# Weighting and summing the indexer's heads: from VectorE operations to matmuls with diagonal weights

## The chip, the cores and the metric

One Trainium2 chip, eight NeuronCores in two dies of four. Each core works on one of the eight sequences of the batch with the same program. The metric is the device time of the slowest core in microseconds; a kernel's time is the median of its runs.

## The reference

One decoder layer over x of shape (8, 2048, 1024). The part that matters here is the indexer that picks the keys of the sparse attention:

```python
logits = jnp.einsum("bqhd,bsd->bqhs", qib, ki).astype(jnp.float32)
score = jnp.einsum("bqh,bqhs->bqs", wib.astype(jnp.float32),
                   jax.nn.relu(logits)) * idx_scale
score = jnp.where(causal[None], score, -jnp.inf)
_, sel = lax.top_k(score, k_sel)
```

There are 8 index heads of 64 dimensions, and k_sel is 256. Each query then runs softmax attention (8 heads of 64, 2 key heads) over its selected keys. Around it stand an input projection, a short gated convolution, two gated branch projections, an output projection, two LayerNorms and a feed-forward block of width 4096.

## The kernel before

All operations go through a small tracker (class Tracker). It appends each operation to its engine's queue in program order and puts waits on semaphores in front of it. So each engine works strictly in the order in which the program emits, and a wait holds everything behind it on that engine. PSUM has eight banks of 2 KB per partition. PsumPool hands them out in rotation: get() takes the bank that was handed out longest ago and isn't held; with hold=True it is skipped until release().

The stages in order: x is loaded, transposed and projected (indexer keys, head weights wi, indexer queries, q, k, V). Then comes the attention, in four chunks of 512 queries (m = 0 to 3), each made of four tiles of 128 queries (i = 0 to 15). topk_chunk(m) computes scores, thresholds and masks of a chunk; attn_chunk(m) its attention. Both are generators, and run_interleaved takes steps of them in turn: topk_chunk(0) alone; then one step of attn_chunk(m) and 3, 2 and 2 steps of topk_chunk(m+1) for m = 0, 1, 2; then attn_chunk(3) with the convolution. Branches, output projection and feed-forward follow.

topk_chunk has three parts. The scores: for each tile i of at least 2, and each key chunk of up to 512 of its 128(i+1) keys, eight heads. Per head a matmul of 64 rows (line 601; even heads use partitions 0 to 63, odd ones 64 to 127) goes to a fresh bank. For six heads ScalarE takes the relu (611) and VectorE multiplies with the head's weight per query and adds to the f32 score in SBUF (613 for head 0, 616 for the others). For heads 3 and 6 VectorE does relu and weight in one operation (606) and adds in a second (608). A step ends after each key chunk. The triangle is added at a tile's end (621). Then the search: maximum and minimum of each tile's scores (646, 647), ten rounds of a Sign with a count on ScalarE (670) and small operations on GpSimd. Then the masks (708, transposes 723, copies 727).

attn_chunk goes over 8 heads. Each head holds one accumulator bank, and for each key block of 128 it issues a 64-row matmul (756), a matmul that adds the mask with the identity as weights (759), an exp on ScalarE (762) and, two blocks later, the matmul with V (746). A step ends every four key blocks. A head ends with the last V matmuls, a reciprocal (777) and a multiply (780) on VectorE, and the release of its bank.

Of the kernel before, what the change touches and what calls it, by code (L numbers as in the profile page):

```python
# [7 lines left out]
F32 = mybir.dt.float32  # L8
BF16 = mybir.dt.bfloat16
ALU = mybir.AluOpType  # L10
# [13 lines left out]
NIT = 10  # L24
NEG = -1.0e30
MASKNEG = -30000.0
DVE_RELU_HEADS = (3, 6)

C_B, C_C, C_U, C_Q, C_K, C_V, C_QI, C_KI, C_WI, C_GA, C_GB = 0, 512, 1024, 1536, 2048, 2176, 2304, 2816, 2880, 2888, 3912

# [309 lines left out]
def _build_body(nc, T, dbg, debug, stop_after):  # L340
# [35 lines left out]
    AR = Arena(nc, int(nc.sbuf_bytes_remaining) - 1024)  # L376
    PS = PsumPool(nc)
# [16 lines left out]
    ident = AR.alloc("ident", [128], BF16)  # L394
    tri = AR.alloc("tri", [128], BF16)
    negtri = AR.alloc("negtri", [128], F32)
# [18 lines left out]
    for tt in range(NT):  # L415
# [6 lines left out]
        for c in range(NCH):  # L422
# [3 lines left out]
                 inc=(c == NCH - 1))  # L426
# [29 lines left out]
    wi = AR.alloc("wi", [NT, 8], F32)  # L456
    for tt in range(NT):
        b = PS.get()
        p = PS.f32(b)[:, 0:72]
        for c in range(NCH):  # L460
# [3 lines left out]
                 reads=[l, r], writes=[p], inc=(c == NCH - 1))  # L464
# [9 lines left out]
                                              op0=ALU.subtract, op1=ALU.mult), reads=[pk, mv], writes=[kn])  # L474
        T.op("dve", lambda e: e.tensor_tensor(out=kn, in0=kn, in1=ikg, op=ALU.mult), reads=[kn, ikg], writes=[kn])
        T.op("dve", lambda e: e.tensor_tensor(out=kn2[:, 0:64], in0=kn, in1=ikb, op=ALU.add),
             reads=[kn, ikb], writes=[kn2[:, 0:64]])
        T.op("dve", lambda e: e.tensor_copy(out=kn2[:, 64:128], in_=kn2[:, 0:64]), reads=[kn2[:, 0:64]],
             writes=[kn2[:, 64:128]])
# [17 lines left out]
    for j in range(4):  # L497
        proj_feat(w_qi, j * 128, None,
                  lambda m, p, j=j: evac_copy(qiT[:, j, m * 512:(m + 1) * 512], p))
# [9 lines left out]
    for j in range(4):  # L509
        proj_feat(w_q, j * 128, None,  # L510
                  lambda m, p, j=j: evac_copy(qT[:, j, m * 512:(m + 1) * 512], p))
    AR.release("w_q")
    kT2 = AR.alloc("kT2", [2, S], BF16)
    for g in range(2):
        proj_feat(w_k[g], 0, None,
                  lambda m, p, g=g: evac_copy(kT2[:, g, m * 512:(m + 1) * 512], p))
# [8 lines left out]
    for tt in range(NT):  # L525
        b = PS.get()
        p = PS.f32(b)[:, 0:128]
        for c in range(NCH):
# [3 lines left out]
                 reads=[l, r], writes=[p], inc=(c == NCH - 1))  # L532
# [15 lines left out]
    if debug:  # L548
# [17 lines left out]
         reads=[negtri], writes=[negtri_b])  # L566
    scores = [AR.alloc("score%d" % i, [S], F32) for i in range(4)]
    maskbs = [AR.alloc("maskb%d" % i, [S], BF16) for i in range(2)]
    rtmps = [AR.alloc("rtmp%d" % i, [512], F32) for i in range(4)]
    ptiles = [AR.alloc("ptile%d" % i, [512], BF16) for i in range(5)]  # L570
    rcs = [AR.alloc("rc%d" % i, [512], F32) for i in range(2)]
    ctr = {"rtmp": 0, "ptile": 0, "rc": 0, "maskb": 0, "junk": 0}
# [9 lines left out]
    def topk_chunk(m):  # L582
# [4 lines left out]
        col = {i: c for c, i in enumerate(sel)}  # L587
        for i in sel:
            N = 128 * (i + 1)
            score = scores[col[i]]  # L590
            for kc in range((N + 511) // 512):
                k0 = kc * 512
                n = min(512, N - k0)
                sc = score[:, k0:k0 + n]
                for h in range(8):
                    e2 = h % 2
                    b = PS.get()
                    p = PS.f32(b)[:, 0:n]
                    l = qiT[64 * e2:64 * e2 + 64, h // 2, i * 128:(i + 1) * 128]
                    r = kiT2[64 * e2:64 * e2 + 64, k0:k0 + n]  # L600
                    T.op("pe", lambda e: e.matmul(out=p, lhsT=l, rhs=r, start=True, stop=True),  # L601
                         reads=[l, r], writes=[p])
                    tv = ring(rtmps, "rtmp")[:, 0:n]
                    wsc = wi[:, i, h:h + 1]
                    if h in DVE_RELU_HEADS:
                        T.op("dve", lambda e: e.tensor_scalar(out=tv, in0=p, scalar1=0.0, scalar2=wsc, op0=ALU.max,  # L606
                                                              op1=ALU.mult), reads=[p, wsc], writes=[tv])
                        T.op("dve", lambda e: e.tensor_tensor(out=sc, in0=sc, in1=tv, op=ALU.add), reads=[sc, tv],  # L608
                             writes=[sc])
                        continue  # L610
                    T.op("act", lambda e: e.activation(out=tv, in_=p, func=AF.Relu), reads=[p], writes=[tv])  # L611
                    if h == 0:
                        T.op("dve", lambda e: e.tensor_scalar(out=sc, in0=tv, scalar1=wsc, scalar2=None,
                                                              op0=ALU.mult), reads=[tv, wsc], writes=[sc])
                    else:
                        T.op("dve", lambda e: e.scalar_tensor_tensor(out=sc, in0=tv, scalar=wsc, in1=sc,  # L616
                                                                     op0=ALU.mult, op1=ALU.add),
                             reads=[tv, wsc, sc], writes=[sc])
                yield
            dg = score[:, 128 * i:128 * (i + 1)]  # L620
            T.op("dve", lambda e: e.tensor_tensor(out=dg, in0=dg, in1=negtri, op=ALU.add),
                 reads=[dg, negtri], writes=[dg])
        taus = {}
        if nb:
            half = (nb + 1) // 2
# [2 lines left out]
            for gi, grp in enumerate(groups):  # L628
# [10 lines left out]
                for lc_, i in enumerate(grp):  # L639
                    c = col[i]  # L640
                    N = 128 * (i + 1)
# [10 lines left out]
                                                             op1=ALU.subtract), reads=[R, lo], writes=[nmid])  # L652
                for lc_ in range(ng):
# [4 lines left out]
                                                          op0=ALU.mult), reads=[pow2, rc_], writes=[o1])  # L658
                    T.op("dve", lambda e: e.tensor_scalar(out=o2, in0=pow2[:, NIT:2 * NIT], scalar1=rc_, scalar2=None,  # L659
                                                          op0=ALU.mult), reads=[pow2, rc_], writes=[o2])  # L660
            for k in range(NIT):
                for st_ in sts:
                    for lc_, i in enumerate(st_["grp"]):
                        c = col[i]
                        N = 128 * (i + 1)
# [29 lines left out]
        for i in tiles:  # L695
            N = 128 * (i + 1)
# [109 lines left out]
    for m in range(3):  # L806
        run_interleaved(attn_chunk(m), topk_chunk(m + 1), 1, [3, 2, 2][m])
    for n_ in (["junk0", "junk1", "negtri_b", "qiT", "kiT2", "wi"] + ["score%d" % i for i in range(4)]
               + ["maskb%d" % i for i in range(2)] + ["rtmp%d" % i for i in range(4)]):
        AR.release(n_)  # L810
    xT = AR.alloc("xT", [NCH, S], BF16)
    T.dma("sp", xT, xT_scr, "xTsp", reads=["xT_scr"], writes=[xT])
# [349 lines left out]
```

How the kernel before makes its waits and increments, by code:

```python
    def _wait(self, E, deps):  # L162
        for k, (sem, val, own) in deps.items():
            if E.seen.get(k, 0) >= val:
                continue
            if own in self.engs:
                P = self.engs[own]
                if P.sem is sem:
                    assert val <= P.count, "wait on future inc (%s waits %s)" % (E.name, own)
            elif own.startswith("dma:"):
                val = self.dma_sems_by_id[k][1]
            E.eng.wait_ge(sem, val)
            E.seen[k] = val
            self.nwaits += 1
# [33 lines left out]
    def dma(self, qname, out, in_, skey, reads=(), writes=(), chain=False):  # L208
        E = self.engs[qname]
        rkeys = self._allkeys(list(reads))
        wkeys = self._allkeys(list(writes))
        deps = self._deps(qname, rkeys, wkeys, True)
        self._wait(E, deps)
        if skey not in self.dma_sems:
            self.dma_sems[skey] = [self._newsem("dma"), 0]
            self.dma_sems_by_id[id(self.dma_sems[skey][0])] = self.dma_sems[skey]
        rec = self.dma_sems[skey]
        if (not chain) and rec[1] > 0 and E.seen.get(id(rec[0]), 0) < rec[1]:
            E.eng.wait_ge(rec[0], rec[1])
            E.seen[id(rec[0])] = rec[1]
            self.nwaits += 1
        rec[1] += 16
        E.eng.dma_start(out=out, in_=in_).then_inc(rec[0], 16)
        self.ninst += 1
        tk = (rec[0], rec[1], "dma:" + str(skey))
        self._update(rkeys, wkeys, tk)
```

## Time and profile before

| | us |
|---|---|
| median of 3 runs | 2063.71 |
| lowest | 2060.21 |
| highest | 2188.53 |
| the profiled execution, its own time | 2059.0 |
| its span on the slowest core (core 0) | 2057.6 |
| spans of the eight cores | 2028.4 to 2057.6 |
| busy: TensorE, VectorE, ScalarE, GpSimd | 1362.1, 820.6, 743.2, 206.5 |

The span runs from the first to the last instruction. A share of busy time over the whole span is an average over stages of different kinds, so the trace is read by stage. In the trace PE is TensorE, PEld its weight loads, DVE VectorE, ACT ScalarE, POOL GpSimd; L601 is line 601 of the kernel. The granted clock (PEclk) is a share of full speed, 1.00 or 0.50 at an instant.

### The profile page before, as it was taken

The page shows a single profiled execution, that of the slowest core. Times are in us where ns is not written, and L with a number is a line of the kernel's source. Part 1 is how long each engine was busy: PE and PEld are TensorE (multiplying, and loading weights), DVE is VectorE, ACT ScalarE, POOL GpSimd, SP SyncE. Part 2 cuts the span into 40 slices and gives each one's busy share as a digit, 9 for nine tenths or more (in the row PEclk, how much of TensorE's full clock was granted, in tenths as well). Part 3 has the DMA queues.
Part 4 walks back from the last instruction along what each step waited for, and adds up shares of the span by engine and source line. Part 5 has one row for each costly group of instructions (what it writes and reads, how often), then busy time and mean ns, then how long its engine had stood idle before and what let it go on. Part 6 is the DMA issues. An engine that isn't in the chain of part 4 may idle for free.

```text
span 2057.6 us, 20576 instructions; the slowest of 8 cores (2028.4 to 2057.6 us)
## 1 busy us (share of the span) xinstructions
PE 1362.1 (66%) x5600; PEld 535.4 (26%) x5704; DVE 820.6 (40%) x1342; ACT 743.2 (36%) x1364; POOL 206.5 (10%) x515
## 2 busy tenths in 40 slices
PE   2268233254446454459988899695562998999997
PEld 1134110011102111011222244242221443444443
DVE  1423458268714888022132352122661232232414
ACT  2111443744486454983333212121453312122221
POOL 0000210300020000120000002122331101000000
PEclk9999555555555555555689899897986999999999
DMA  7212000000000000024000500207947908467351
GB/s 167 106 21 16 1 1 0 1 1 0 1 0 1 1 1 1 0 46 98 0 1 0 75 8 1 41 1 145 223 162 151 158 32 154 82 125 111 96 79 41
DMA packets 69006, 110.47 MB, mean 54 GB/s; under 512 B 9632, under 2 KB 51744, under 8 KB 68640
## 3 DMA queue, kind: packets, MB, share of 16 engines
q0 software_dynamic: 55216, 56.51, 19.3%
q1 hardware_dynamic: 13680, 52.66, 7.5%
q8 instruction: 49, 0.80, 0.2%
q14 instruction: 61, 0.50, 0.1%
HBM read 144.70 MB, written 20.97 MB: 81 GB/s over the span
## 4 chain that ended last, share of the span: by engine, by line
PE 48%; DVE 20%; issue 12%; DMA 9%; ACT 8%; POOL 1%; DVEq 1%; ACTq 0%; SPq 0%; POOLq 0%; another core or an unknown queue 0%
PE psum L1096 11%; PE psum L1070 9%; PE psum L899 5%; ACT arena L670 5%; PE psum L822 5%; DMA arena<-w_up 4%; DVE arena L777 4%; PE psum L746 3%; DMA arena<-x 3%; PE psum L442 3%; PE psum L756 3%; PE psum L759 3%; DVE arena L616 3%; PE psum L910 3%; DVE arena L606 2%
## 5 line engine op out<-in xcount | busy, mean ns | idle before, releaser
L746 PE MATMUL psum<-arena 128*128 128x512 bf16 (+3 forms) x319 | 150.8, 492 | 184.8 <-ACT arena L762 157.0
L1070 PE MATMUL psum<-arena 128*128 128x512 bf16 x1003 | 228.5, 388 | 44.6 <-DMA arena<-w_up 43.6
L762 ACT ACTIVATE arena<-psum 128x512 bf16<-128x512 f32 (+1 forms) x320 | 163.5, 533 | 212.6 <-PE psum L759 208.1
L1096 PE MATMUL psum<-arena 128*128 128x512 bf16 x1004 | 220.6, 379 | 1.1
L777 DVE RECIPROCAL arena<-psum 64x512 f32<-64x512 f32 x32 | 107.4, 3355 | 242.1 <-PE psum L746 241.7
L670 ACT ACTIVATE arena<-arena 128x384 bf16<-128x384 f32 (+13 forms) x140 | 182.3, 1303 | 57.5 <-DVE arena L659 24.3
L756 PE MATMUL psum<-arena 64*128 64x512 bf16 (+1 forms) x320 | 154.8, 484 | 38.8 <-DVE arena L780 21.1
L601 PE MATMUL psum<-arena 64*128 64x512 bf16 (+3 forms) x304 | 86.1, 537 | 139.8 <-DVE arena L606 74.4
L611 ACT ACTIVATE arena<-psum 128x512 f32<-128x512 f32 (+3 forms) x228 | 118.3, 545 | 161.7 <-PE psum L601 76.4
L1070 PEld LDWEIGHTS psum<-arena 128*128 128x128 bf16 x1024 | 101.8, 100 | 170.5 <-issue 55.0
L759 PE MATMUL psum<-arena 128*128 128x512 bf16 (+3 forms) x298 | 143.5, 482 | 0.0
L616 DVE SCALAR_TENSOR_TENSOR arena<-arena 128x512 f32<-128x512 f32 (+3 forms) x190 | 130.1, 685 | 26.7 <-DVE arena L608 9.5
L1073 ACT ACTIVATE arena<-psum 128x512 bf16<-128x512 f32 x128 | 75.7, 596 | 179.1 <-PE psum L1070 173.7
L1075 DVE TENSOR_TENSOR arena<-arena 128x512 bf16<-128x512 bf16 x128 | 53.9, 425 | 201.5 <-ACT arena L1073 201.1
L1096 PEld LDWEIGHTS psum<-arena 128*128 128x128 bf16 x1024 | 100.2, 98 | 120.8
L899 PE MATMUL psum<-arena 128*128 128x512 bf16 x500 | 118.3, 387 | 17.4 <-DMA arena<-w_in 16.7
L822 PE MATMUL psum<-arena 128*128 128x512 bf16 x374 | 97.4, 415 | 20.9 <-DVE arena L780 19.8
L390 ACT ACTIVATE arena<-arena 128x1 f32<-128x1 f32 x48 | 9.7, 203 | 270.6 <-DVE arena L388 270.6
L912 DVE TENSOR_TENSOR arena<-psum,arena 128x512 f32<-128x512 f32 x64 | 44.3, 692 | 139.8 <-PE psum L910 133.4
L901 ACT ACTIVATE arena<-psum 128x512 f32<-128x512 f32 x64 | 38.1, 597 | 144.0 <-PE psum L899 137.1
L746 PEld LDWEIGHTS psum<-arena 128*128 128x128 bf16 x320 | 34.3, 112 | 210.6 <-issue 209.6
L1004 PE MATMUL psum<-arena 128*128 128x512 bf16 x249 | 68.5, 432 | 24.0 <-DMA arena<-w_o 23.4
(102 smaller groups left out, 1402.7 us busy)
## 6 DMA issues: line engine op xcount, KB each, us to landing
arena<-w_up POOLq DMA_DIRECT2D x32, 1024.0 KB, 9.9
arena<-x SPq DMA_DIRECT2D x32, 512.0 KB, 4.5
arena<-w_in POOLq DMA_DIRECT2D x9, 1024.0 KB, 18.0
arena<-w_down POOLq DMA_DIRECT2D x8, 1024.0 KB, 54.1
h_scr<-arena SPq DMA_DIRECT2D x16, 512.0 KB, 4.1
arena<-h_scr SPq DMA_DIRECT2D x16, 512.0 KB, 13.8
out<-arena SPq DMA_DIRECT2D x16, 512.0 KB, 2.6
xT_scr<-arena SPq DMA_DIRECT2D x1, 4096.0 KB, 13.1
```

What stands on the lines that cost most here:

```text
L611: T.op("act", lambda e: e.activation(out=tv, in_=p, func=AF.Relu), reads=[p], writes=[tv])
L616: T.op("dve", lambda e: e.scalar_tensor_tensor(out=sc, in0=tv, scalar=wsc, in1=sc, op0=ALU.mult, op1=ALU.add), reads=[tv, wsc, sc], writes ...
L670: T.op("act", lambda e: e.activation(out=jn, in_=sN, func=AF.Sign, bias=mc, scale=1.0, accum_out=ck), reads=[sN, mc], writes=[jn, ck])
L746: T.op("pe", lambda e: e.matmul(out=ao_, lhsT=va_, rhs=pv_, start=(j_ == 0), stop=(j_ == jmax)), reads=[va_, pv_], writes=[ao_], inc=(j_ = ...
L756: T.op("pe", lambda e: e.matmul(out=p, lhsT=l, rhs=r, start=True, stop=False), reads=[l, r], writes=[p], inc=False)
L759: T.op("pe", lambda e: e.matmul(out=p, lhsT=ident, rhs=mt, start=False, stop=True), reads=[ident, mt], writes=[p])
L762: T.op("act", lambda e: e.activation(out=pv, in_=p, func=AF.Exp, scale=0.125), reads=[p], writes=[pv])
L777: T.op("dve", lambda e: e.reciprocal(out=rcv, in_=den), reads=[den], writes=[rcv])
L822: T.op("pe", lambda e: e.matmul(out=p, lhsT=l, rhs=r, start=(c == 0), stop=(c == NCH - 1)), reads=[l, r], writes=[p], inc=(c == NCH - 1))
L899: T.op("pe", lambda e: e.matmul(out=p, lhsT=l, rhs=r, start=(c == 0), stop=(c == NCH - 1)), reads=[l, r], writes=[p], inc=(c == NCH - 1))
L1070: T.op("pe", lambda e: e.matmul(out=p, lhsT=l, rhs=r, start=(c == 0), stop=(c == NCH - 1)), reads=[l, r], writes=[p], inc=(c == NCH - 1))
L1096: T.op("pe", lambda e: e.matmul(out=p, lhsT=l, rhs=rr, start=(f == 0), stop=(f == NF - 1)), reads=[l, rr], writes=[p], inc=(f == NF - 1))
```

## The change

The weighting and the sum over heads go to TensorE. For each query tile VectorE builds eight 128x128 bf16 matrices dw: the identity with its rows scaled by the head's weight of that query. Per key chunk one more PSUM bank is held as accumulator. ScalarE takes the relu of all eight heads, now into bf16 (six buffers instead of four f32 ones), and a matmul with dw as weights and the relu as moving operand accumulates it. These matmuls are emitted two heads behind the scores. At the end of a chunk VectorE copies the accumulator to the score tile; over the last 128 columns of a tile the copy is an addition of the triangle. Only the last accumulation raises a semaphore.

```diff
-DVE_RELU_HEADS = (3, 6)
...
-    rtmps = [AR.alloc("rtmp%d" % i, [512], F32) for i in range(4)]
+    rtmps = [AR.alloc("rtmp%d" % i, [512], BF16) for i in range(6)]
+    dws = [AR.alloc("dw%d" % i, [8, 128], BF16) for i in range(4)]
...
+            for h in range(8):
+                dwt = dws[c_][:, h, :]
+                wsc = wi[:, i, h:h + 1]
+                T.op("dve", lambda e: e.tensor_scalar(out=dwt, in0=ident, scalar1=wsc, scalar2=None, op0=ALU.mult),
+                     reads=[ident, wsc], writes=[dwt])
             for kc in range((N + 511) // 512):
                 k0 = kc * 512
                 n = min(512, N - k0)
                 sc = score[:, k0:k0 + n]
+                sb_ = PS.get(hold=True)
+                sacc = PS.f32(sb_)[:, 0:n]
+                pendq = []
+
+                def emit_acc(it):
+                    tv_, h_ = it
+                    dw_ = dws[c_][:, h_, :]
+                    T.op("pe", lambda e: e.matmul(out=sacc, lhsT=dw_, rhs=tv_, start=(h_ == 0), stop=(h_ == 7)),
+                         reads=[dw_, tv_], writes=[sacc], inc=(h_ == 7))
                 for h in range(8):
...
-                    if h in DVE_RELU_HEADS:
-                        T.op("dve", lambda e: e.tensor_scalar(out=tv, in0=p, scalar1=0.0, scalar2=wsc, op0=ALU.max,
-                                                              op1=ALU.mult), reads=[p, wsc], writes=[tv])
-                        T.op("dve", lambda e: e.tensor_tensor(out=sc, in0=sc, in1=tv, op=ALU.add), reads=[sc, tv],
-                             writes=[sc])
-                        continue
                     T.op("act", lambda e: e.activation(out=tv, in_=p, func=AF.Relu), reads=[p], writes=[tv])
-                    if h == 0:
-                        T.op("dve", lambda e: e.tensor_scalar(out=sc, in0=tv, scalar1=wsc, scalar2=None,
-                                                              op0=ALU.mult), reads=[tv, wsc], writes=[sc])
-                    else:
-                        T.op("dve", lambda e: e.scalar_tensor_tensor(out=sc, in0=tv, scalar=wsc, in1=sc,
-                                                                     op0=ALU.mult, op1=ALU.add),
-                             reads=[tv, wsc, sc], writes=[sc])
+                    pendq.append((tv, h))
+                    if len(pendq) > 2:
+                        emit_acc(pendq.pop(0))
+                while pendq:
+                    emit_acc(pendq.pop(0))
+                if k0 + n == N:
+                    nd = n - 128
+                    if nd > 0:
+                        T.op("dve", lambda e: e.tensor_copy(out=sc[:, 0:nd], in_=sacc[:, 0:nd]), reads=[sacc],
+                             writes=[sc[:, 0:nd]])
+                    T.op("dve", lambda e: e.tensor_tensor(out=sc[:, nd:n], in0=sacc[:, nd:n], in1=negtri, op=ALU.add),
+                         reads=[sacc, negtri], writes=[sc[:, nd:n]])
+                else:
+                    T.op("dve", lambda e: e.tensor_copy(out=sc, in_=sacc), reads=[sacc], writes=[sc])
+                PS.release(sb_)
                 yield
-            dg = score[:, 128 * i:128 * (i + 1)]
-            T.op("dve", lambda e: e.tensor_tensor(out=dg, in0=dg, in1=negtri, op=ALU.add),
-                 reads=[dg, negtri], writes=[dg])
```

## Rows read from the trace of the kernel before

**Rows 1.** Busy time in the four score stretches: window, length, engines with instruction counts, clock

```profile
211.14:232.39 21.25, 5.52 (x16) 1.53 (x16) 15.89 (x38) 8.27 (x25) 0.00 (x0) 0.60 0.00 1
275.31:338.80 63.49, 24.70 (x84) 7.58 (x84) 52.87 (x87) 26.54 (x56) 0.00 (x0) 0.50 0.00 1
433.36:535.59 102.23, 46.67 (x145) 13.00 (x147) 84.57 (x129) 44.70 (x89) 0.00 (x0) 0.52 0.00 1
660.14:796.60 136.46, 67.93 (x200) 17.70 (x203) 112.37 (x170) 62.41 (x122) 0.00 (x0) 0.53 0.00 1
```

**Rows 2.** Groups by shape, 205 to 800 us: busy us, mean ns, idle before

```profile
L616 DVE SCALAR_TENSOR_TENSOR arena<-arena 128x512 f32<-128x512 f32 x140 | 105.2, 751 | 19.0 <-DVE arena L608 6.9 <-DVE arena L616 1.6 <-DVE arena L613 1.4
L611 ACT ACTIVATE arena<-psum 128x512 f32<-128x512 f32 x168 | 95.6, 599 | 121.2 <-PE psum L601 64.6 <-DVE arena L608 28.2 <-DVE arena L616 11.2
...
L611 ACT ACTIVATE arena<-psum 128x384 f32<-128x384 f32 x24 | 11.2, 493 | 12.0 <-DVE arena L608 5.4 <-PE psum L601 2.9 <-DVE arena L616 2.2
```

**Rows 3.** Timeline of VectorE: head 0 of two consecutive key chunks

```profile
308.07 0.48 DVE L613 TENSOR_SCALAR arena<-arena 128x512 f32<-128x512 f32 x1
...
315.80 0.42 DVE L613 TENSOR_SCALAR arena<-arena 128x384 f32<-128x384 f32 x1
```

**Rows 4.** Waits, 180 to 900 us: total us, times, longest

```profile
PE psum L601 <- DVE arena L606: 74.4, 40, 2.7
```

**Rows 5.** Timelines of VectorE and of TensorE behind the last score stretch

```profile
796.18 0.29 DVE L621 TENSOR_TENSOR arena<-arena 128x128 f32<-128x128 f32 x1
...
796.60 1.89 DVE L646 TENSOR_REDUCE arena<-arena 128x1 f32<-128x1664 f32 x1
...
830.40 0.59 PE L746 MATMUL psum<-arena 128*128 128x512 bf16 x1 [20.58 <-ACT arena L762]
```

**Rows 6.** A copy out of PSUM (groups by line) and a scaling of one tile (timeline)

```profile
L453 DVE CAST arena<-psum 128x512 bf16<-128x512 f32 x5 | 3.5, 692 | 13.8 <-PE psum L442 13.8
...
216.49 0.22 DVE L565 TENSOR_SCALAR arena<-arena 128x128 bf16<-128x128 f32 x1
```

**Rows 7.** Timeline, all engines: handoffs between TensorE and ScalarE

```profile
740.18 1.57 ACT L762 ACTIVATE arena<-psum 128x512 bf16<-128x512 f32 x3
...
740.91 0.59 PE L746 MATMUL psum<-arena 128*128 128x512 bf16 x1 [0.85 <-ACT arena L762]
...
742.94 2.36 PE L601 MATMUL psum<-arena 64*128 64x512 bf16 x9
...
743.75 2.74 ACT L611 ACTIVATE arena<-psum 128x512 f32<-128x512 f32 x5 [0.48 <-DVE arena L616]
```

**Rows 8.** Timeline of TensorE where attention runs alone

```profile
930.09 0.61 PE L759 MATMUL psum<-arena 128*128 128x512 bf16 x1
930.49 0.63 PE L746 MATMUL psum<-arena 128*128 128x512 bf16 x1
931.05 0.61 PE L756 MATMUL psum<-arena 64*128 64x512 bf16 x1
931.59 0.61 PE L759 MATMUL psum<-arena 128*128 128x512 bf16 x1
...
938.59 0.50 PE L756 MATMUL psum<-arena 64*128 64x384 bf16 x1
939.02 0.50 PE L759 MATMUL psum<-arena 128*128 128x384 bf16 x1
```

**Rows 9.** Timeline, all engines: the end of a head inside a score stretch

```profile
296.83 3.36 DVE L777 RECIPROCAL arena<-psum 64x512 f32<-64x512 f32 x1
...
301.20 2.24 PE L601 MATMUL psum<-arena 64*128 64x256 bf16 x11 [11.92 <-DVE arena L780]
...
302.26 0.35 DVE L613 TENSOR_SCALAR arena<-arena 128x256 f32<-128x256 f32 x1 [1.21 <-ACT arena L611]
```

**Rows 10.** Busy time where attention runs alone, columns as in rows 1

```profile
930.00:940.00 10.00, 10.00 (x22) 1.65 (x21) 0.00 (x0) 3.91 (x7) 0.00 (x0) 0.50 1.05 220
...
1000.00:1010.00 10.00, 9.96 (x24) 1.90 (x22) 2.52 (x1) 3.85 (x8) 0.00 (x0) 0.50 0.00 0
```

**Rows 11.** Timeline of TensorE at the higher clock

```profile
642.65 0.39 PE L756 MATMUL psum<-arena 64*128 64x512 bf16 x1 [0.26 <-issue]
...
642.97 0.39 PE L759 MATMUL psum<-arena 128*128 128x512 bf16 x1
...
643.29 0.39 PE L756 MATMUL psum<-arena 64*128 64x512 bf16 x1
```

More of the change, by code:

```diff
@@ L589, in topk_chunk @@
             N = 128 * (i + 1)
-            score = scores[col[i]]
+            c_ = col[i]
+            score = scores[c_]
+            for h in range(8):
[3 more added lines that the diff above has]
+                     reads=[ident, wsc], writes=[dwt])
             for kc in range((N + 511) // 512):
@@ L603, in topk_chunk @@
                     tv = ring(rtmps, "rtmp")[:, 0:n]
-                    wsc = wi[:, i, h:h + 1]
-                    if h in DVE_RELU_HEADS:
-                        T.op("dve", lambda e: e.tensor_scalar(out=tv, in0=p, scalar1=0.0, scalar2=wsc, op0=ALU.max,
-                                                              op1=ALU.mult), reads=[p, wsc], writes=[tv])
-                        T.op("dve", lambda e: e.tensor_tensor(out=sc, in0=sc, in1=tv, op=ALU.add), reads=[sc, tv],
-                             writes=[sc])
-                        continue
-                    T.op("act", lambda e: e.activation(out=tv, in_=p, func=AF.Relu), reads=[p], writes=[tv])
-                    if h == 0:
-                        T.op("dve", lambda e: e.tensor_scalar(out=sc, in0=tv, scalar1=wsc, scalar2=None,
-                                                              op0=ALU.mult), reads=[tv, wsc], writes=[sc])
-                    else:
-                        T.op("dve", lambda e: e.scalar_tensor_tensor(out=sc, in0=tv, scalar=wsc, in1=sc,
-                                                                     op0=ALU.mult, op1=ALU.add),
-                             reads=[tv, wsc, sc], writes=[sc])
+                    T.op("act", lambda e: e.activation(out=tv, in_=p, func=AF.Relu), reads=[p], writes=[tv])
+                    pendq.append((tv, h))
[13 more added lines that the diff above has]
+                PS.release(sb_)
                 yield
-            dg = score[:, 128 * i:128 * (i + 1)]
-            T.op("dve", lambda e: e.tensor_tensor(out=dg, in0=dg, in1=negtri, op=ALU.add),
-                 reads=[dg, negtri], writes=[dg])
         taus = {}
@@ L808, in _build_body @@
     for n_ in (["junk0", "junk1", "negtri_b", "qiT", "kiT2", "wi"] + ["score%d" % i for i in range(4)]
-               + ["maskb%d" % i for i in range(2)] + ["rtmp%d" % i for i in range(4)]):
+               + ["maskb%d" % i for i in range(2)] + ["rtmp%d" % i for i in range(6)] + ["dw%d" % i for i in range(4)]):
         AR.release(n_)
```

## The prediction

> **What bounds the kernel now.** I looked first at where the edit lies: the indexer's scores, which are computed in four stretches. The table of busy time per stretch [rows 1] covers each from its first score matmul (in the first one the score work proper begins some 5 us later) to the reduction that follows the last score operation: 21.3, 63.5, 102.2 and 136.5 us. In the last three VectorE is busy 83%, 83% and 82%, TensorE 39 to 50%, ScalarE 42 to 46%, and TensorE's granted clock is 0.50 to 0.53, the lower of its two levels (1.2 and 2.4 GHz). VectorE is the bound there. The groups by shape [rows 2] show why: a scalar_tensor_tensor over 128x512 f32 takes 751 ns, 140 times. A full key chunk (512 keys, eight heads) goes by on VectorE in 7.73 us: from 308.07 to 315.80 [rows 3]. The waits say the same from the other side: TensorE waits for the VectorE head operation that frees a PSUM bank [rows 4]. So the attention matmuls between the chunks cost nothing now; they run under VectorE's backlog.
>
> Behind a stretch nothing starts early: the first reduction follows the last score operation on VectorE [rows 5], and the threshold search needs those reductions. TensorE's next attention steps then wait 20.58 us for ScalarE [rows 5]. So I let the end of a stretch move the rest of the kernel one for one, and the search, the rest of attention and all later stages keep their times.
>
> **What the change removes.** All VectorE work of the eight heads: 7.1 us or so busy per full chunk. What VectorE keeps is one copy out of PSUM (692 ns for 128x512 [rows 6]), the triangle add, and eight 128x128 scalings per query tile, 112 in all. Such a scaling of one f32 tile took 0.22 us [rows 6], so a whole tile's eight take under 2 us and start right behind the previous copy; the first accumulation needs only the first of them, about when it could start anyway. I count them at nothing, 3 us for all 14 tiles if that cover fails. ScalarE takes over two relus per chunk: 76 more at up to 599 ns [rows 2], some 45 us in all. A run of five takes 2.74 us [rows 7], so eight need 4.4 us of a chunk; that is hidden only while a chunk lasts clearly longer.
>
> **What it adds: the price of the new matmuls.** The new order on TensorE is score 0, 1, 2, then accumulate 0, score 3, accumulate 1 and so on, and three accumulations at the end. Scores use 64 rows of the array, accumulations all 128. Neither the accumulation nor the alternation exists in the trace. The nearest rows are attention steps, which alternate a 64-row matmul (L756), a 128-row mask matmul (L759) and a 128-row PV matmul (L746) [rows 8]: 128 after 128 starts 0.40 us later, 64 after 128 0.56 us, 128 after 64 0.54 us, all at 512 columns. So an accumulation costs between 0.40 and 0.56 us; it can't be below that, since nothing else leaves TensorE's queue. I take the alternating values, because that is the order written: 1.10 us for each head. Today two scores of neighbouring heads lie in different halves of the array and overlap (nine in 2.36 us [rows 7]); of that only heads 0 and 1 are left.
>
> A full chunk, step by step. Score 0 starts; its relu starts 0.81 us later (742.94 to 743.75 [rows 7]); what waits for ScalarE starts 0.73 us after ScalarE did (740.18 to 740.91 [rows 7]). So accumulate 0 starts at 1.54. Five pairs of 1.10 bring accumulate 5 to 7.04; score 7 was at 6.50, so its relu and accumulate 7 come at 6.50 + 1.54 = 8.04. The next score follows 0.5 later: **8.54 us on TensorE, against 7.73 on VectorE before.** ScalarE's 4.4 fits under it.
>
> In the three stretches there are 27 full chunks: 27 x 8.54 = 230.6 us. Each stretch has also one chunk of 384, 256 and 128 keys. Such a chunk's path holds about 13 matmul streams, each 0.11 us shorter per 128 columns (0.54 to 0.43 [rows 8]), and two relus (599 against 493 ns [rows 2]): 1.64 us less per 128 keys, so 6.9, 5.3 and 3.6, 15.8 per stretch, 47.4 for three.
>
> What was hidden now counts. Attention inside the stretches amounts to 28.5 full key blocks (2.5, 9 and 17, a diagonal step of 512, 384, 256 and 128 columns as 2.5) of three matmuls, 1.50 us each [rows 8]: 42.8 us. At the five head ends inside, the bank of the finished head is the next one handed out, to the new accumulator, whose first matmul waits for reciprocal and multiply: queued behind a copy, they end some 6 us after the last PV, where accumulate 0 could have started after 2.3, so 3.7 each, 18.5 us (today VectorE itself loses 4.2 us and a restart each time: 296.83 to 301.20, then 302.26 [rows 9]). After a chunk the accumulator's bank is the next one handed out. A following chunk hides that, because its first accumulation is 1.5 us away; an attention step starts with that very bank and waits for the copy, 0.81 + 0.69 + 0.1 - 0.55 = 1.05 us, six times: 6.3. A last copy per stretch ends 1.2 us behind: 3.6.
>
> Sum: 230.6 + 47.4 + 42.8 + 18.5 + 6.3 + 3.6 = 349 us, against 63.5 + 102.2 + 136.5 = 302: **47 us longer.** The first stretch stays as it is: its relus start when the V tiles are done, about 216.3 (the f32 scaling of rows 6 stands right behind them), 0.8 us into a chunk; 6.9 + 8.54 us and 1.2 for the copy then end at 232.1, where it ends today at 232.4.
>
> The same sort of sum for the kernel before (27 x 7.73, narrow chunks at about 17 per stretch, as that of 256 keys took 5.8, from 302.26 to 308.07 [rows 3, 9], five head ends at 5.4) gives 287 of 302 us, 5% short, as small waits are left out. 5% of 349 is 17 us; I add a fifth of it, 4 us, and keep the whole for the upper end. The profiled execution took 2059.0 us, so 2110; its median run is 2063.7, 5 us higher, and the forecast for a median is **2114 us**, +2.4%.
>
> **The clock, the one thing that could turn this round.** At 2.4 GHz everything above shrinks. What the trace shows for dense work of this kind speaks against it: from 930 us attention runs alone, TensorE is busy 100% of the slice, and the granted clock stays at 0.50 [rows 10], and so it does at 1000 us. One matmul in three is 64-row there; in the new chunks it is one in two, with waits besides. The Trainium skill, "TensorE: Matmul & The Clock Gate", section "Why this matters for your kernels", says that TensorE kept busy without a break is released to the full clock. The 930 us row does not agree; by the rule the time would be that of rival A.
>
> **Rival A: the clock rises (0.08).** At 2.4 GHz a 64-row and a 128-row matmul of 512 columns alternate at 0.32 us (642.65, 642.97, 643.29 [rows 11]). Relus start 0.24 us sooner, so accumulate 0 at 1.30, accumulate 5 at 4.50, accumulate 7 at 4.18 + 1.30 = 5.48, the chunk 5.8 us: 27 x 2.74 = 74 us less, some 8 for narrow chunks, attention at two thirds 15. That is 97 us, so 2017, faster than before by over 2%. With the high clock in half of the stretches the change would be worth nothing. For it: more matmuls per microsecond than now, and 0.53 instead of 0.50 in today's longest stretch shows that short lifts occur. Against it: rows 10. Partial lifts, ending between 2050 and 2090, get 0.10.
>
> **Rival B: the switch between 64 and 128 rows costs nothing (0.18).** If weights were loaded under the running matmul, a pair would take twice 0.40 us. Then accumulate 5 is at 5.54, accumulate 7 at 5.14 + 1.54 = 6.68, the chunk 7.2: 36 us less for full chunks, 4 for narrow ones, so 2074, no change to speak of. For it: 128 after 128 does start after 0.40. Against it: each switch in rows 8, without exception. The Trainium skill has this as a rule, in the same page's "Step-by-step: what each phase is for": weight loads are pulled ahead of matmuls in flight when their row groups don't conflict or they go to the background buffer. The trace agrees only between matmuls of equal rows.
>
> **Rival C: more handoffs than I count (0.06).** Two banks held leaves six in rotation, and each accumulation adds a wait on ScalarE in front of everything that TensorE has queued. At 1 us more per chunk, 2141 and above. Against it: in steady alternation a relu is done 0.6 us or more before its turn.
>
> That VectorE stays the bound can't be: its load per chunk falls to a tenth.
>
> **How the numbers follow.** The forecast case, 2095 to 2140, has 0.58. A measurement of this kernel tells about 2% from no change, which is 2105 on the slow side and 2022 on the fast side. Slower: most of the forecast case (0.46) and rival C, 0.52. Within 2%: the rest of the forecast case (0.12), rival B and the partial lifts, 0.40. Faster: rival A, 0.08. The range takes in rival B, part of the partial lifts and the 17 us of small waits: 2070 to 2138.
>
> **What would show it.** In the trace after: VectorE below 30% in the three stretches and TensorE above 85%, with 0.50 to 0.55 as granted clock; a full chunk of about 8.5 us between first scores; gaps of 0.54 and 0.56 us between score and accumulation; waits of TensorE for the multiply at head ends of some 3.7 us; the stretches at about 67, 117 and 165 us. A granted clock near 1 there, or an even 0.40 us pitch, makes the prediction wrong.

## The result, and the profile after

The changed kernel takes 2106.06 us (median of 10 runs) against 2063.72 for the kernel before: a ratio of 1.0218 with a 95% interval of [1.018, 1.0257]. It is slower by 42 us; 2114 was forecast, in a range of 2070 to 2138. A median is over all runs of a kernel, a ratio leaves out those in a slower state that now and then takes any kernel (one die at a lower clock, or a time over 1.5% above the kernel's fastest); of the six runs of e1_release below that leaves two, of 1988 and 2006 us. The profiled execution has a span of 2104.2 us on its slowest core, 46.6 more than before.

VectorE lost 200 us of work and TensorE gained 183, as the first part of the page shows (busy us, share of the span, instructions):

```profile
PE 1544.8 (73%) x5898; PEld 561.9 (27%) x6008; DVE 620.7 (29%) x1109; ACT 785.8 (37%) x1440; POOL 207.5 (10%) x515
```

The same four stretches as [rows 1], with the same columns (window, length, busy time of TensorE, its weight loads, VectorE, ScalarE and GpSimd, granted clock, DMA):

```profile
209.92:230.40 20.48, 14.30 (x31) 3.00 (x32) 6.35 (x35) 10.02 (x27) 0.00 (x0) 0.52 0.00 1
273.18:341.22 68.04, 57.58 (x141) 12.54 (x143) 12.88 (x39) 33.24 (x69) 0.00 (x0) 0.50 0.00 1
435.68:552.82 117.14, 100.14 (x230) 20.31 (x233) 19.79 (x45) 55.89 (x109) 0.00 (x0) 0.50 0.00 1
673.23:837.85 164.62, 143.22 (x316) 27.77 (x321) 22.56 (x49) 79.01 (x149) 0.00 (x0) 0.50 0.00 0
```

The three long stretches take 68.0, 117.1 and 164.6 us, 349.8 together; the forecast was 67, 117 and 165. Before they took 302.2. So they are 47.6 us longer, where the whole span is 46.6, and the rest of the kernel kept its time to about a microsecond. The bound has changed sides: VectorE is busy 14 to 19% of these stretches (82 to 83% before), TensorE 85 to 87%. And the granted clock reads 0.50 in all three: although TensorE works almost without a break, it stays at 1.2 GHz.

The timeline of TensorE over one full key chunk shows where the time goes (start, us, line: 616 is a score matmul, 608 an accumulation; in brackets the idle time ahead; PEld is the load of the weights for the matmul below it):

```profile
273.18 1.03 PE L616 MATMUL psum<-arena 64*128 64x512 bf16 x3
274.62 0.58 PE L608 MATMUL psum<-arena 128*128 128x512 bf16 x1 [0.41 <-ACT arena L619]
275.14 0.60 PE L616 MATMUL psum<-arena 64*128 64x512 bf16 x1
275.67 0.10 PEld L608 LDWEIGHTS psum<-arena 128*128 128x128 bf16 x1 [0.44 <-issue]
275.67 0.61 PE L608 MATMUL psum<-arena 128*128 128x512 bf16 x1
276.22 0.60 PE L616 MATMUL psum<-arena 64*128 64x512 bf16 x1
...
279.99 1.65 PE L608 MATMUL psum<-arena 128*128 128x512 bf16 x3
281.58 0.39 PE L616 MATMUL psum<-arena 64*128 64x128 bf16 x3
```

Three scores lead; accumulate 0 waits 0.41 us for its relu and starts 1.44 us after score 0 (1.54 forecast). From there a matmul starts every 0.52 to 0.55 us, the gaps that [rows 8] gave for attention. The next chunk begins at 281.58, 8.40 us after this one (8.54 forecast; 7.73 on VectorE before, [rows 3]). The weights of a matmul are loaded as it starts, not earlier (275.67, both).

TensorE's waits from the first score of the first long stretch to the end of the last (total us, times, longest; waits of attention between the stretches are left out):

```profile
...
PE psum L608 <- DVE arena L793: 16.5, 5, 3.8
PE psum L608 <- ACT arena L619: 13.2, 27, 0.7
...
PE psum L769 <- DVE arena L633: 3.8, 4, 0.9
...
PE psum L616 <- DVE arena L633: 3.1, 5, 0.6
```

The first row shown is the five head ends: the accumulator got the bank that the finished attention head had just given back, and waits for its multiply (L793). The second is accumulate 0 behind its relu, 0.41 us as above. The last two are the bank of the accumulator that is handed out again while VectorE still copies it (L633).

### The profile page after: what moved, and what is told of

It reads as the page before. It is cut to its first block, busy times and chain, and to the rows that moved or that the text cites. A ratio compares the mean times of both kernels' runs of the same rounds, so it can differ in the third digit from the quotient of the medians.

```text
span 2104.2 us, 20637 instructions; the slowest of 8 cores (2077.6 to 2104.2 us)
## 1 busy us (share of the span) xinstructions
PE 1544.8 (73%) x5898; PEld 561.9 (27%) x6008; DVE 620.7 (29%) x1109; ACT 785.8 (37%) x1440; POOL 207.5 (10%) x515
## 4 chain that ended last, share of the span: by engine, by line
PE 60%; DVE 12%; issue 9%; DMA 9%; ACT 8%; POOL 1%; DVEq 0%; ACTq 0%; SPq 0%; POOLq 0%
PE psum L1109 10%; PE psum L1083 9%; PE psum L608 7%; PE psum L912 5%; PE psum L616 5%; ACT arena L683 5%; PE psum L835 4%; PE psum L769 4%; DMA arena<-w_up 4%; PE psum L759 4%; DVE arena L790 4%; PE psum L772 4%; PE psum L441 3%; DMA arena<-x 3%; PE psum L923 3%
## 5 line engine op out<-in xcount | busy, mean ns | idle before, releaser
L759 PE MATMUL psum<-arena 128*128 128x512 bf16 (+3 forms) x318 | 150.7, 493 | 157.8 <-ACT arena L775 133.8
L619 ACT ACTIVATE arena<-psum 128x512 bf16<-128x512 f32 (+3 forms) x304 | 157.2, 544 | 143.6 <-PE psum L616 143.5
L608 PE MATMUL psum<-arena 128*128 128x512 bf16 (+3 forms) x295 | 154.1, 551 | 36.1 <-DVE arena L793 16.5
L616 PE MATMUL psum<-arena 64*128 64x512 bf16 (+3 forms) x304 | 140.3, 554 | 11.8 <-DVE arena L633 3.1
L1083 PEld LDWEIGHTS psum<-arena 128*128 128x128 bf16 x1024 | 102.1, 100 | 170.2 <-issue 55.4
L772 PE MATMUL psum<-arena 128*128 128x512 bf16 (+3 forms) x299 | 144.0, 482 | 0.3 <-ACT arena L740 0.3
L1109 PEld LDWEIGHTS psum<-arena 128*128 128x128 bf16 x1024 | 100.2, 98 | 120.8
L835 PE MATMUL psum<-arena 128*128 128x512 bf16 x377 | 96.7, 412 | 21.0 <-DVE arena L793 20.6
L769 PEld LDWEIGHTS psum<-arena 64*128 64x128 bf16 x320 | 31.5, 99 | 193.1 <-issue 190.7
## 6 DMA issues: line engine op xcount, KB each, us to landing
xT_scr<-arena SPq DMA_DIRECT2D x1, 4096.0 KB, 13.2
```

The source lines that it names most:

```text
L608: T.op("pe", lambda e: e.matmul(out=sacc, lhsT=dw_, rhs=tv_, start=(h_ == 0), stop=(h_ == 7)), reads=[dw_, tv_], writes=[sacc], inc=(h_ == 7))
L759: T.op("pe", lambda e: e.matmul(out=ao_, lhsT=va_, rhs=pv_, start=(j_ == 0), stop=(j_ == jmax)), reads=[va_, pv_], writes=[ao_], inc=(j_ = ...
L772: T.op("pe", lambda e: e.matmul(out=p, lhsT=ident, rhs=mt, start=False, stop=True), reads=[ident, mt], writes=[p])
L835: T.op("pe", lambda e: e.matmul(out=p, lhsT=l, rhs=r, start=(c == 0), stop=(c == NCH - 1)), reads=[l, r], writes=[p], inc=(c == NCH - 1))
L1083: T.op("pe", lambda e: e.matmul(out=p, lhsT=l, rhs=r, start=(c == 0), stop=(c == NCH - 1)), reads=[l, r], writes=[p], inc=(c == NCH - 1))
L1109: T.op("pe", lambda e: e.matmul(out=p, lhsT=l, rhs=rr, start=(f == 0), stop=(f == NF - 1)), reads=[l, rr], writes=[p], inc=(f == NF - 1))
```

## The experiments

Eight kernels were run. In this table the stretches are those of each kernel's profiled execution, from the first score to the reduction behind the last; the ratio is to the kernel before, timed on the same chip.

| kernel | median us | ratio, 95% interval | three long stretches, us | clock there |
|---|---|---|---|---|
| before | 2063.72 | 1 | 302.2 | 0.50 to 0.53 |
| the change | 2106.06 | 1.0218 [1.018, 1.0257] | 349.8 | 0.50 |
| e1_release | 2044.94 | 0.9684 [0.9614, 0.9754] | 316.0 | 0.50 to 0.59 |
| e2_fullrows | 1995.28 | 0.9663 [0.9618, 0.9709] | 240.4 | 0.88 to 0.90 |
| e3_scores_first | 1972.88 | 0.9565 [0.9526, 0.9604] | 225.5 | 0.85 to 0.88 |
| e4_two_heads | 2025.63 | 0.9819 [0.9779, 0.986] | 277.4 | 0.50 to 0.61 |
| e5_before_release | 1967.88 | 0.9525 [0.9461, 0.9589] | 293.4 | 0.50 to 0.55 |
| e6_first_release | 1907.39 | 0.9188 [0.9133, 0.9244] | 217.5 | 0.86 to 0.94 |
| e7_no_attention_inside | 2099.65 (one run) | | 288.6 | 0.50 |
| e8_mixed_release | 1877.48 | 0.9016 [0.8935, 0.9098] | 190.4 | 0.79 to 0.96 |

**Full rows: what the change between 64 and 128 rows costs.** The order, the number and the waits of all matmuls stay; only the rows of the score matmuls change. The scores of single heads are left out by it, so it selects other keys and is no candidate.

```diff
-                    l = qiT[64 * e2:64 * e2 + 64, h // 2, i * 128:(i + 1) * 128]
-                    r = kiT2[64 * e2:64 * e2 + 64, k0:k0 + n]
+                    l = qiT[:, h // 2, i * 128:(i + 1) * 128]
+                    r = kiT2[:, k0:k0 + n]
```

> Every score matmul takes all 128 rows (the sum of two heads' scores, so the selection is a different one); order, count, columns and waits stay. Theory (a change between 64 and 128 rows costs TensorE 0.1 to 0.16 us): the even pitch is about 0.43 us, a full chunk takes 7.2 to 7.4 us instead of 8.4, the stretches 312 to 318 us, the kernel 2066 to 2074 us. Rival 1 (the gaps of 0.54 us come from the waits on ScalarE between the matmuls, not from the rows): no change, 2100 to 2108 us. Rival 2 (half-filled rows are what keeps the clock down): granted clock above 0.8 in the stretches, a chunk under 6 us, below 2030 us.

The time of 1995 us lies beyond both the theory's figure and no change, and the three figures of rival 2 came true. Two things happened, and the trace tells them apart. TensorE's timeline in the first chunk, while the clock was still at 0.50 (270.72 to 275.00):

```profile
272.68 0.63 PE L616 MATMUL psum<-arena 128*128 128x512 bf16 x1
273.11 0.63 PE L608 MATMUL psum<-arena 128*128 128x512 bf16 x1
273.54 0.63 PE L616 MATMUL psum<-arena 128*128 128x512 bf16 x1
273.54 0.15 PEld L608 LDWEIGHTS psum<-arena 128*128 128x128 bf16 x1 [0.28 <-issue]
273.96 0.63 PE L608 MATMUL psum<-arena 128*128 128x512 bf16 x1
```

The pitch is 0.43 us where the changed kernel has 0.54, with the same waits on ScalarE in the queue. So the 0.11 us belong to the rows, and rival 1 falls. Where they go, the loads show: here the weights of the matmul at 273.96 are loaded at 273.54, under the matmul before it, in the changed kernel only as the matmul starts. Per chunk 0.11 us a matmul is some 1.2 us, or 33 for the 27 full chunks, as expected. The Trainium skill, "TensorE: Matmul & The Clock Gate", Part 3 ("The mechanism"), says that a weight load overlaps a matmul in flight only when their row groups differ. The trace agrees for 64 rows against 128 (0.54 us), which share a half; it doesn't where both have all 128 rows, as the load is hidden there (0.43 us).

The rest of the gain is the clock, in the windows of the three stretches:

```profile
270.72:318.04 47.32, 35.04 (x140) 11.58 (x142) 12.87 (x38) 31.03 (x69) 0.00 (x0) 0.88 0.00 1
412.34:493.52 81.18, 61.43 (x230) 19.06 (x233) 19.78 (x44) 52.92 (x110) 0.00 (x0) 0.90 0.00 1
617.70:729.58 111.88, 86.81 (x317) 25.83 (x321) 22.55 (x49) 73.62 (x150) 0.00 (x0) 0.90 0.00 1
```

The granted clock is 0.88 to 0.90, with TensorE busy 74 to 78%: less busy than in the changed kernel, and yet mostly at 2.4 GHz; a full chunk at a mean clock of 0.89 takes 5.09 us (294.81 to 299.90). So rival A of the prediction was a real possibility that this kernel missed. Busy time doesn't tell the two kernels apart, but it runs on over the 0.11 us by which a change of rows delays the next start: before its clock rose (at 275.4) this kernel started a matmul of 512 columns every 0.43 us, the changed one every 0.54. Whether empty rows or the slower pace kept the clock down, as rival 2 has the first, isn't shown.

**Scores first.** All eight scores of a chunk, then all eight accumulations; ten relu buffers instead of six.

```diff
-    rtmps = [AR.alloc("rtmp%d" % i, [512], BF16) for i in range(6)]
+    rtmps = [AR.alloc("rtmp%d" % i, [512], BF16) for i in range(10)]
...
-                    if len(pendq) > 2:
+                    if len(pendq) > 7:
                         emit_acc(pendq.pop(0))
```

> All eight score matmuls of a chunk come first, then the eight accumulations (ten relu buffers). Theory: scores overlap in pairs again and there is one change of rows instead of twelve, so ScalarE's relus become the bound: a full chunk takes about 6.0 us, the stretches about 265 us, the kernel 2015 to 2030 us, faster than the kernel before. Rival 1 (the columns at 1.2 GHz are the price whatever the order): sixteen streams of 0.43 and the tail, 7.5 us a chunk, 2070 us. Rival 2 (latency of the handoffs to ScalarE and back): the tail of the last relus is longer, 8 us a chunk and more, 2090 us or above.

The same work in another order takes 124 us less in the stretches, and the kernel becomes faster than the one before. TensorE's timeline of two chunks, the first at a clock of 0.51, the second (661.75 to 666.90) at 1.00:

```profile
269.66 2.51 PE L616 MATMUL psum<-arena 64*128 64x512 bf16 x8
272.11 3.54 PE L608 MATMUL psum<-arena 128*128 128x512 bf16 x8
275.57 0.34 PE L616 MATMUL psum<-arena 64*128 64x128 bf16 x6
...
661.75 1.06 PE L616 MATMUL psum<-arena 64*128 64x512 bf16 x6
...
666.90 0.82 PE L616 MATMUL psum<-arena 64*128 64x512 bf16 x6
```

At the low clock a full chunk takes 5.91 us (6.0 expected) instead of 8.40: eight scores fit in 2.5 us, as neighbouring heads start in pairs, and eight accumulations of equal rows follow at 0.43. ScalarE isn't the bound there, though the theory had it so: its eight relus take 4.03 us from 270.36, and TensorE works on until 275.57. So the 6.0 came out by a path that wasn't the one named. At the high clock the chunk takes 5.15, and there the relus, again 4.03 us, set the pace of the accumulations. So of some 3.2 us per chunk the order itself gives 2.5 and the clock 0.8. Both rivals fall: the columns at 1.2 GHz are no fixed price, and the tail of relus isn't longer. The time of 1973 beat the 2015 to 2030 expected because a lift of the clock was not counted on; it also speeds up the attention inside the stretches.

**The bank that comes back first.** The pool puts a released bank at the end of its order.

```diff
     def release(self, b):
         self.held.discard(b)
+        self.order.remove(b)
+        self.order.append(b)
```

> Only the bank rotation changes: a released bank goes to the end of the order. Theory (TensorE's own queue is the path in the score stretches, so its stalls count in full): the waits for the head end's multiply and for the copy of the accumulator vanish, the three stretches go from 350 us to about 325, and the waits of attention and convolution behind head ends give some 10 to 20 us more: 2060 to 2075 us. Rival (a stall of TensorE there is filled by ScalarE's relus that catch up, so it costs nothing): 2100 to 2106 us.

The first two stretches, at clocks of 0.50 and 0.52, give 3.0 and 9.5 us (68.04 to 65.04, 117.14 to 107.69): one head end of 3.7, and two with two copies, 9.5. The theory holds there, though three waits for the multiply are left, 3.4 us in all. The third gives 21, over the 11.6 that its stalls are worth, with its clock at 0.59. The windows of the stretches:

```profile
274.44:339.48 65.04, 59.02 (x145) 12.73 (x144) 12.87 (x38) 33.24 (x69) 0.00 (x0) 0.50 0.00 1
429.14:536.83 107.69, 100.09 (x234) 20.22 (x233) 20.36 (x48) 55.88 (x109) 0.00 (x0) 0.52 0.00 1
652.15:795.37 143.22, 132.79 (x322) 27.41 (x321) 25.15 (x58) 79.06 (x149) 0.00 (x0) 0.59 0.00 1
```

What was expected wrongly is the rest of the kernel: 10 to 20 us were counted, and the profiled execution shows 83 (117 us of span less 34 in the stretches). Some 9 of it lie ahead of the last stretch and 74 behind it: 41 where attention runs beside the convolution, whose matmuls span 159 us here (1004.2 to 1163.3) and 200 in the changed kernel (1057.5 to 1257.6), 11 ahead of that, and 22 after it, which is no more than the cores of one execution differ there. One window of attention beside the convolution with the new rotation, then one with the old, in the changed kernel:

```profile
1050.00:1100.00 50.00, 50.00 (x206) 16.98 (x204) 16.95 (x15) 21.57 (x39) 0.10 (x1) 1.00 0.00 1
```

```profile
1093.00:1143.00 50.00, 41.53 (x147) 12.63 (x149) 18.23 (x13) 17.75 (x33) 0.10 (x1) 0.86 0.00 0
```

TensorE no longer stands at each head end, its clock no longer falls there, and it gets 206 matmuls through where it got 147. Rival (stalls are filled anyway) falls.

The cores of this execution differ by 45 us (1942.1 to 1987.4) where those of the changed kernel differ by 27, and the clock has a part in it. From 930 to 970 us attention runs alone on each of them; on five it has the higher clock and ends 18 to 30 us sooner, counted from the last stretch's end; on three, the slowest among them, it has the lower one. First core 4, the slowest, then core 0:

```profile
930.00:970.00 40.00, 39.92 (x87) 7.12 (x87) 8.09 (x4) 16.04 (x29) 0.00 (x0) 0.50 0.51 89
```

```profile
930.00:970.00 40.00, 38.85 (x145) 10.54 (x148) 12.13 (x6) 26.96 (x50) 0.00 (x0) 1.00 0.47 74
```

So the same program, each core on its own sequence, with one matmul in three of 64 rows, runs at either level. What decides between them isn't shown; it may also be why the runs of this kernel lie so far apart.

**The same rotation in the kernel before.** A control, since the gain outside the stretches has nothing to do with the change.

> The kernel before with the new bank rotation alone. Theory (in its score stretches VectorE is the path, so TensorE's stalls cost nothing there; what the rotation gave outside the stretches, 83 us in the profiled execution, has nothing to do with the change): the three stretches stay at 300 to 305 us, the kernel at 1970 to 2020 us. Rival (the rotation only pays with the accumulations on TensorE): 2050 to 2062 us.

The ratio is 0.9525 and the time a little below the span expected; the rotation gave the changed kernel about as much (0.9684 against 1.0218, a factor of 0.948). Its stretches shorten by 9 us, from 302 to 293, where none was expected: at a head end VectorE now goes from the reciprocal to head 0 of the next chunk in 4.14 us (297.86 to 302.00) instead of 5.43 [rows 9], so the restart it had lost was a small part of the path there too. The main gain, 77 us, is outside, 44 of it beside the convolution, whose matmuls span 157 us instead of 201. These waits of TensorE in the kernel before, from 797 to 1260 us, are gone in it (L780 is the multiply, L822 a convolution matmul, L746 one of attention):

```profile
PE psum L822 <- DVE arena L780: 19.8, 4, 5.0
PE psum L746 <- DVE arena L780: 11.3, 7, 2.5
```

So it must not be credited to accumulations on TensorE: against this kernel, with its 0.9525, the change together with the rotation alone, 0.9684, is still slower, by 1.7% and with intervals that lie apart (the 0.9684 is from two runs).

**Two heads back on VectorE.** Heads 3 and 6 take relu and weight in one VectorE operation, and their sum is added to the accumulator in the copy.

```diff
+                    if h in (3, 6):
+                        dv = dtmps[h // 6][:, 0:n]
+                        wsc = wi[:, i, h:h + 1]
+                        T.op("dve", lambda e: e.tensor_scalar(out=dv, in0=p, scalar1=0.0, scalar2=wsc, op0=ALU.max,
+                                                              op1=ALU.mult), reads=[p, wsc], writes=[dv])
+                        continue
```

> Heads 3 and 6 go back to VectorE (relu and weight in one operation, one addition), the accumulator takes the other six. Theory: two accumulations and four changes of rows fewer, and scores 3 and 4, 6 and 7 overlap again: a full chunk takes 6.4 us on TensorE, VectorE's four operations of 3 us hide under it; the stretches about 285 us, the kernel 2035 to 2050 us. Rival (the fixed handoffs at both ends of a chunk are the price, not the matmuls in between): below 0.8 us a chunk, 2085 us or above.

A full chunk takes 6.33 us (6.4 expected), the stretches 277 (285), the kernel 2026, a little below the 2035 to 2050 expected; the clock is at 0.61 in the second stretch. TensorE's timeline, first scores of two neighbouring chunks:

```profile
269.81 1.03 PE L617 MATMUL psum<-arena 64*128 64x512 bf16 x3
...
276.14 0.39 PE L617 MATMUL psum<-arena 64*128 64x128 bf16 x3
```

Two accumulations fewer shorten the chunk by 2.07 us, about 1.0 each: an accumulation costs its stream and the row changes around it, as summed in the prediction. The fixed ends of a chunk are not the price.

**Attention outside the stretches.** The 8, 12 and 16 score steps of a chunk are emitted ahead of the interleaving.

```diff
-        run_interleaved(attn_chunk(m), topk_chunk(m + 1), 1, [3, 2, 2][m])
+        tk_ = topk_chunk(m + 1)
+        for _ in range([8, 12, 16][m]):
+            next(tk_)
+        run_interleaved(attn_chunk(m), tk_, 1, [3, 2, 2][m])
```

> The changed kernel with all score chunks of a query chunk emitted ahead of the interleaving, so no attention step lies inside the stretches. Theory (43 us of attention, 18 of head ends and 6 of copies are paid inside them): the three stretches fall from 350 us to about 282, as long as the clock stays at 0.50; a full chunk stays at 8.4 us. The kernel's own time is no measure, since more attention then runs alone. Rival (attention fills gaps between the score matmuls): the stretches stay above 320 us.

At the same clock as in the change:

```profile
272.45:332.59 60.14, 53.99 (x129) 11.58 (x130) 9.46 (x40) 32.03 (x66) 0.00 (x0) 0.50 0.00 1
426.53:524.05 97.52, 84.75 (x191) 17.14 (x194) 17.04 (x51) 49.70 (x96) 0.00 (x0) 0.50 0.00 1
663.11:794.08 130.97, 115.82 (x254) 22.72 (x258) 19.89 (x54) 67.94 (x128) 0.00 (x0) 0.50 0.00 1
```

The sum is 288.6 us where 282 were expected, 61 less than 350. But two head ends are still in it: the last head of attention ahead of the second and third stretch ends just as the stretch begins, and TensorE waits in the first chunk for VectorE's multiply and for the scalings (L595) queued behind it:

```profile
431.00 0.58 PE L616 MATMUL psum<-arena 64*128 64x512 bf16 x1 [3.86 <-DVE arena L793]
...
667.86 0.58 PE L608 MATMUL psum<-arena 128*128 128x512 bf16 x1 [3.73 <-DVE arena L595]
```

These two chunks take 11.96 and 11.70 us, the other full ones 8.45 to 8.56, so 6.6 us come off. Then the chunks by themselves take 282, as expected, and attention with all its head ends and copies some 68 of the 350, where 67 were expected. Rival (attention fills gaps) falls.

**Scores first with the new rotation, and with two heads on VectorE.**

> Scores first and the new bank rotation together. Theory (two separate gains): the stretches fall from 226 us to about 205, as five head ends and six copies no longer stall, and the rest by some 80 us: 1870 to 1900 us. Rival (both gains come from the same lift of the clock and don't add up): 1950 us or above.

1907 us is just above the span expected. The stretches fall by 8 us only, not by 20, and a wait of TensorE, longer in sum than the 13.2 us (5 times) of scores first alone, shows why (L618 is a score, L795 the multiply):

```profile
PE psum L618 <- DVE arena L795: 20.3, 6, 4.0
```

With all eight scores first, six free banks are used up before the multiply at a head's end is done, so a late score of the next chunk, mostly the seventh, meets the released bank after all. The gain outside is there. Rival (not additive) falls.

> As scores first with the new rotation, and heads 3 and 6 on VectorE (relu and weight, two additions). Theory (with the scores first ScalarE's eight relus of 4.4 us are the longest chain in a chunk of about 5.2 us): with six relus and six accumulations a full chunk takes about 4.3 us, the stretches 15 to 25 us less than without it, 1850 to 1885 us. Rival (TensorE is the bound of that version already, or the clock falls with fewer matmuls): no gain or a loss of up to 20 us.

1877 us, within the span expected, and the fastest of all: the stretches take 190 us, 27 less than without VectorE's heads (15 to 25 expected), and the kernel is 9.8% below the kernel before, with intervals that lie apart from those of the version without VectorE's heads. Its third stretch takes 87.15 us where that version took 101.51:

```profile
576.58:663.73 87.15, 69.79 (x291) 20.82 (x290) 57.74 (x108) 56.72 (x118) 0.00 (x0) 0.96 0.00 1
```

TensorE 80%, VectorE 66% and ScalarE 65% busy: the work lies on three engines. The same stall is left, a bank behind the multiply (L803), in the timeline of TensorE:

```profile
611.44 0.70 PE L621 MATMUL psum<-arena 64*128 64x512 bf16 x2 [3.81 <-DVE arena L803]
```

## Why the prediction was right

- **What bounds.** VectorE bounded the stretches before, and TensorE does after; the end of a stretch moved the rest one for one. Outside the stretches no part changed by more than 6 us, and their sum by about 1.
- **The chunk.** 8.54 forecast, 8.40 measured for the first one and 8.45 to 8.56 in e7_no_attention_inside; the gaps of 0.54 and 0.56 are there, and full rows without them show 0.43. Rival B falls by this.
- **What had been hidden.** With attention outside, 61 us fall off, and 68 without the two head ends that still stand in that kernel; 67.6 were summed (42.8, 18.5 and 6.3). The head ends measured 16.5, the copies 6.9.
- **Narrow chunks.** One of 128 keys takes 4.1 us (281.58 to 285.70) where 3.6 were summed; the other two widths, in e7_no_attention_inside, 5.5 and 7.0 where 5.3 and 6.9 were. That is some 2 us too little in all, and about as much was summed too much on the full chunks. So the total of 349 against 349.8 rests on terms that are each right to about 2 us, and only their cancelling is luck.
- **VectorE's scalings.** Eight take 1.38 us, and accumulations wait for them (L595) 4.3 us in all in the three stretches and the first one; 3 were named as the price of a failed cover. The whole is small.
- **The 8 us above the measured median.** 4 were added for small waits that the sum turned out not to lack; the other 4 or so are the difference between the profiled execution and the median of before, which was 5 us then and is 1 in the changed kernel.
- **The clock.** Rightly forecast at the lower level, from [rows 10], but with less ground than it seemed: the same attention, alone on TensorE, ran at the higher level on five cores of e1_release, so those rows show a level that such work can have, not one that it must have. The other argument, more 64-row matmuls, fits e2_fullrows, which is less busy and runs at 0.88 to 0.90; the one difference in what is issued there is the rows, and with them the pace. What was not tried is a kernel in which rows fill the array at the changed kernel's own pace, so how rows and pace share in the lift stays open.

## What to carry to other kernels

When work is moved to an engine that looks half idle, look at what fills its idle half: 43 us of attention had been free only because TensorE waited. On TensorE the order of matmuls is a price of its own: group those of 64 rows so that halves overlap, group those of equal rows, and change between them once per key chunk rather than once per matmul; the same change, so ordered, gains 4.4% where it lost 2.2%. Let a bank pool hand out the bank released last as the last one, and test such a side fix on the old kernel as well, or its gain is credited to the change.

## What the runs showed of the hardware that was not expected

The granted clock followed what was issued more than how busy TensorE was: 0.50 at 85 to 87% busy with 64-row and 128-row matmuls in turn, 0.88 to 0.90 at 74 to 78% with 128 rows throughout, 0.85 to 0.88 with 64-row scores that overlap in pairs (78 to 81% busy). The Trainium skill, "TensorE: Matmul & The Clock Gate", section "Why this matters for your kernels", asks only that TensorE be kept busy without a break; by busy time these rows don't bear that out, as the busiest of the three was the one at the lower clock, and from 274.62 to 281.97 its TensorE shows no idle time at all. Nor is a level tied to the instructions: attention alone ran at 0.50 on some cores and at 1.00 on others of one execution of e1_release.

Short stalls of TensorE at head ends cost more than their length. Behind the last stretch of the changed kernel TensorE waits 20.6 + 12.8 us in eleven of them; without them, in e1_release, 74 us went there, 41 of them beside the convolution, and the clock stayed at 1.00 beside the convolution, where it had been falling to 0.86 as a mean. The kernel before shows the same: 31.1 us of such waits, and 44 us less beside the convolution without them.
